# Attention's softmax division moved from the probabilities to the finished pair of heads

**Profiler page.** One profiled execution on the slowest core, in us unless ns is written; L12 is line 12 of the kernel. 1 busy time (PEld: TensorE's weight loads), 2 busy tenths in 40 slices (PEclk: granted clock), 3 DMA queues, 4 the chain that ended last, 5 costly groups with the idle time before them and its releaser, 6 DMA issues.

```text
span 3389.6 us, 47920 instructions
## 1 busy us (share of the span) xinstructions
PE 3334.5 (98%) x18368; PEld 2740.6 (81%) x18368; DVE 2094.2 (62%) x2991; ACT 1541.7 (45%) x2418; POOL 2007.8 (59%) x2336
## 2 busy tenths in 40 slices
PE   9999999999999999999999999999999999999999
PEld 8888868888888888758888886788788877888887
DVE  5556776644764477876645678326766685238667
ACT  4334554333533355575333547434444566334444
POOL 6555655555655557754665558555655676546664
PEclk9999999999999999999999999999999999999999
DMA  5223303233232412202332220123222210332321
GB/s 175 81 86 120 104 26 120 80 112 112 81 106 87 136 61 94 84 2 85 125 112 100 81 87 23 61 90 125 100 100 87 92 60 14 98 114 88 111 100 62
DMA packets 89267, 303.42 MB, mean 90 GB/s; under 512 B 10448, under 2 KB 15056, under 8 KB 88656
## 3 DMA queue, kind: packets, MB, share of 16 engines
q1 hardware_dynamic: 86928, 298.27, 26.0%
q10 hardware_dynamic: 2112, 2.10, 0.2%
HBM read 296.13 MB, written 2.10 MB: 88 GB/s over the span
## 4 chain that ended last, share of the span: by engine, by line
PE 44%; DVE 10%; issue 2%; POOL 1%; ACT 1%; DMA 0%; DVEq 0%; ACTq 0%; POOLq 0%
PE bank L426 8%; PE bank L427 8%; PE bank L428 8%; PE bank L983 3%; PE bank L985 3%; PE bank L984 3%; PE bank L1324 1%; DVE red L1347 1%; PE scores L1270 1%; PE bank L2437 1%; PE bank L1289 1%; PE bank L2438 1%; PE bank L2439 1%; POOL extra_lo L415 1%; DVE sqsum L584 1%
## 5 line engine op out<-in xcount | busy, mean ns | idle before, releaser
L415 POOL TENSOR_TENSOR w_lo<-w_raw,w_hi 128x256 fp32r<-128x256 f32 x1754 | 1380.2, 822 | 1048.8 <-ACT w_hi L388 798.4
L426 PE MATMUL bank<-xh,w_hi 128*128 128x512 f32 x2544 | 994.2, 391 | 4.1 <-issue 1.5
L428 PE MATMUL bank<-xh,w_lo 128*128 128x512 f32 x2544 | 988.6, 389 | 0.0
L427 PE MATMUL bank<-xl,w_hi 128*128 128x512 f32 x2544 | 988.4, 389 | 0.0
L388 ACT ACTIVATE w_hi<-w_raw 128x1024 fp32r<-128x1024 f32 (+2 forms) x485 | 498.9, 1039 | 672.4 <-DMA w_raw<-in_ffn_up 272.1
L426 PEld LDWEIGHTS bank<-xh,w_hi 128*128 128x128 f32 x2544 | 477.8, 188 | 103.8 <-issue 3.2
L428 PEld LDWEIGHTS bank<-xh,w_lo 128*128 128x128 f32 x2544 | 477.6, 188 | 99.8
L427 PEld LDWEIGHTS bank<-xl,w_hi 128*128 128x128 f32 x2544 | 477.9, 188 | 96.7 <-issue 0.5
L1106 DVE TENSOR_TENSOR y_tok<-y_tok,bank 128x512 f32<-128x512 f32 x232 | 157.5, 685 | 224.0 <-PE bank L985 224.0
L415 POOL TENSOR_TENSOR extra_lo<-extra_raw,w_hi 128x256 fp32r<-128x256 f32 x208 | 187.1, 932 | 138.9 <-ACT w_hi L388 119.4
L1140 DVE TENSOR_TENSOR work<-bank,sqsum 128x512 f32<-128x512 f32 x88 | 60.7, 690 | 268.1 <-PE bank L428 268.1
(11 more groups left out here) (460 smaller groups left out, 6170.9 us busy)
## 6 DMA issues: line engine op xcount, KB each, us to landing
w_raw<-in_ffn_up SPq DMA_DIRECT2D x176, 512.0 KB, 3.5
w_raw<-in_b_ffn_up SPq DMA_DIRECT2D x64, 512.0 KB, 3.6
extra_raw<-in_ffn_down SPq DMA_DIRECT2D x52, 512.0 KB, 4.5
w_raw<-in_b_gates SPq DMA_DIRECT2D x48, 512.0 KB, 3.5
extra_raw<-in_b_ffn_down SPq DMA_DIRECT2D x40, 512.0 KB, 4.6
w_raw<-in_od_in SPq DMA_DIRECT2D x33, 512.0 KB, 3.6
w_raw<-in_b_in SPq DMA_DIRECT2D x24, 512.0 KB, 3.8
w_raw<-in_ffn_down SPq DMA_DIRECT2D x20, 512.0 KB, 3.5
```

Source lines behind the costliest of these rows:

```text
L415: ins = pool.tensor_tensor(lo_of(g, part), raw_of(g, part), hi_of(g, part).bitcast(F32), ALU.subtract)
L426: pe.matmul(out, wh, hi, start=first, stop=False)
L427: pe.matmul(out, wh, lo, start=False, stop=False)
L428: return pe.matmul(out, wl, hi, start=False, stop=last)
```

**Starting point.**

| what | us |
|---|---|
| median of 3 runs | 3390.3 (3389.56 to 3391.41) |
| the profiled execution's own time | 3391.45 |
| its span in the trace | 3389.6 |
| TensorE busy / VectorE / ScalarE / GpSimd | 3334.5 / 2094.2 / 1541.7 / 2007.8 |
| GpSimd multiply of the probabilities (L1416), 88 of them, mean 1.721 | 151.3 |
| row maxima (L1347), 88 of them, mean 1.111 | 97.8 |
| first and last such GpSimd multiply, even mixer | starts at 439.6 and 491.9 |
| the same, first mix2 mixer | starts at 2047.7 and 2140.8 |
| the same, second mix2 mixer | starts at 2764.6 and 2858.5 |

**Task.**

```python
# even mixer: 12 query heads, 4 key/value heads, blocks of 128 queries, |q - k| <= 128, one sink logit per head
m = jnp.maximum(jnp.max(s, axis=-1, keepdims=True), sk)
p = jnp.exp(s - m)
denom = jnp.sum(p, axis=-1, keepdims=True) + jnp.exp(sk - m)
o = jnp.einsum('bnhgqk,bnkhd->bnqhgd', (p / denom).astype(v.dtype), vw)
...
# mix2: 8 grouped heads and 8 latent heads, all 512 keys for every block of 128 queries
sc = jnp.einsum('bqhgd,bkhd->bhgqk', qblk, k).astype(jnp.float32) * scale
p = jax.nn.softmax(sc, axis=-1).astype(v.dtype)
return jnp.einsum('bhgqk,bkhd->bqhgd', p, v)
```

**Modification.** The probabilities are no longer multiplied by the inverted sums. For each pair of heads VectorE writes the inverted sums of its four units as eight columns of a 128 x 32 tile, turns that tile in 32 x 32 blocks, and the SyncE queue stores the eight rows of 128 in DRAM (four transfers) and reads them back as a 128 x 512 tile in which all 64 rows of a head hold that head's inverted sums (two transfers, spread over the rows). VectorE multiplies the pair's finished output in PSUM by this tile, ScalarE rounds the product, and the rest is subtracted by GpSimd, for the last pair of a stretch by VectorE. The transfers stand in the queue of the weight loads, behind the loads issued ahead. In the even mixer the turns are now made in halves of 64 rows as in mix2, and so are the masks, whose identity and mask tiles get a form for each half; the even table is 128 columns wider. Not shown are the new tile views (`m_raw`, `ya_raw`, `yb_raw`), semaphores, and the column numbers of the table that move by 128.

```diff
@@ -204,6 +204,10 @@
         sb("fill", [P, 48])
+        inverse = sb("inverse", [P, 2, 32])
+        inverse_t = sb("inverse_t", [P, 2, 32])
+        norm_a = sb("norm_a", [P, S])
+        inverse_rows = nc.dram_tensor("inverse_rows", (2, 8, P), F32, kind="Internal").ap()
...
@@ -1269,34 +1278,27 @@
                                            stop=u["closes"] and p == last, skip_group_check=True)
-                    for side in range(2):
-                        for at, mask in u["masks"]:
-                            mm = pe.matmul(scores[g % 2][:, side, at:at + P], e_ident[:], e_mask[:, mask, :], start=False,
-                                           stop=True, skip_group_check=True)
+                    for at, mask in u["masks"]:
+                        for h in range(2):
+                            for side, rows in enumerate((slice(0, HD), slice(HD, P))):
+                                mm = pe.matmul(scores[g % 2][:, side, at:at + P], e_ident[rows, h, :], e_mask[rows, mask, h, :],
+                                               start=False, stop=h == 1, skip_group_check=True)
                     if not u["joint"]:
                         mm.then_inc(scores_ready, 1)
                 if 0 <= s - BEHIND < n:
                     u, g = units[s - BEHIND], c.units + s - BEHIND
-                    pe.wait_ge(probs_scaled, g + 1)
-                    if u["rows"]:
-                        if g:
-                            pe.wait_ge(copied_a, g)
-                            pe.wait_ge(copied_b, g)
-                        for side in range(2):
-                            for j in range(S // P):
-                                for t, rows in enumerate((slice(0, HD), slice(HD, P))):
-                                    at = (side * (S // P) + j) * HD
-                                    mm = pe.transpose(bank[TURNED + t][:, at:at + HD], pbuf[rows, g % 4, side, j * P:(j + 1) * P],
-                                                      ident[rows, rows])
-                                    if (side, j) == (1, S // P - 1):
-                                        mm.then_inc(turned_b if t else turned_a, 1)
-                    for side, (done, free) in () if u["rows"] else enumerate(((turned_a, copied_a), (turned_b, copied_b))):
-                        if g:
-                            pe.wait_ge(free, g)
+                    pe.wait_ge(probs_ready, g + 1)
+                    if g:
+                        pe.wait_ge(copied_a, g)
+                        pe.wait_ge(copied_b, g)
+                    for side in range(2):
                         for j in range(u["keys"] // P):
-                            mm = pe.transpose(bank[TURNED + side][:, j * P:(j + 1) * P],
-                                              pbuf[:, g % 4, side, j * P:(j + 1) * P], ident[:])
-                        mm.then_inc(done, 1)
+                            for t, rows in enumerate((slice(0, HD), slice(HD, P))):
+                                at = (side * (u["keys"] // P) + j) * HD
+                                mm = pe.transpose(bank[TURNED + t][:, at:at + HD], pbuf[rows, g % 4, side, j * P:(j + 1) * P],
+                                                  ident[rows, rows])
+                                if (side, j) == (1, u["keys"] // P - 1):
+                                    mm.then_inc(turned_b if t else turned_a, 1)
...
@@ -1315,7 +1317,7 @@
                     if u["n"] == 0 and hd >= 2:
-                        pe.wait_ge(head_split, hd - 1)
+                        pe.wait_ge(head_normed, hd - 1)
...
@@ -1328,10 +1330,8 @@
 
-            if not u["rows"]:
-                return turned[g % 2][:, t, 0:u["keys"]], bank[TURNED + t][:, 0:u["keys"]]
-            return (turned[g % 2][:].rearrange("p a (j t q) -> p (a j) t q", t=2, q=HD)[:, :, t, :],
-                    bank[TURNED + t][:].rearrange("p (j q) -> p j q", q=HD))
+            return (turned[g % 2][:, :, 0:u["keys"]].rearrange("p a (j t q) -> p a j t q", t=2, q=HD)[:, :, :, t, :],
+                    bank[TURNED + t][:, 0:u["keys"]].rearrange("p (a j q) -> p a j q", a=2, q=HD))
...
@@ -1342,8 +1342,6 @@
                     dve.wait_ge(scores_ready, g + 1)
-                    if g >= 4:
-                        dve.wait_ge(probs_scaled, g - 3)
...
@@ -1360,7 +1358,14 @@
                         ch.link(dve.tensor_tensor(r[:, 4:6], r[:, 4:6], r[:, 6:8], ALU.add))
-                    dve.reciprocal(r[:, 8:10], r[:, 4:6]).then_inc(sums_inverted, 1)
+                    hd = c.heads + u["head"]
+                    if u["n"] == 0 and hd >= 2:
+                        dve.wait_ge(inverse_stored[hd % 2], 64 * (hd // 2))
+                    if hd < 2:
+                        dve.wait_ge(pool_made, 3)
+                    ch.link(dve.reciprocal(inverse[:, hd % 2, 0:8].rearrange("p (a n) -> p a n", n=4)[:, :, u["n"]], r[:, 4:6]))
+                    if u["n"] == 3:
+                        dve.transpose(inverse_t[:, hd % 2, :], inverse[:, hd % 2, :]).then_inc(sums_turned, 1)
...
@@ -1370,13 +1375,17 @@
                     u, hd = units[e], c.heads + units[e]["head"]
-                    dve.wait_ge(head_rounded, hd + 1)
-                    dve.tensor_tensor(u["lo"], bank[HEADS[hd % 2]][:], u["hi"].bitcast(F32), ALU.subtract)\
-                       .then_inc(head_split, 1)
+                    dve.wait_ge(attended, c.units + e + 1)
+                    dve.wait_ge(inverse_spread[hd % 2], 32 * (hd // 2 + 1))
+                    dve.tensor_tensor(u["raw"], bank[HEADS[hd % 2]][:], u["norm"], ALU.mult).then_inc(head_normed, 1)
+                    if e == n - 1:
+                        dve.wait_ge(head_split, hd)
+                        dve.wait_ge(head_rounded, hd + 1)
+                        dve.tensor_tensor(u["lo"], u["raw"], u["hi"].bitcast(F32), ALU.subtract).then_inc(head_split, 1)
 
         def attend_act(act, c, units, turned, extra=()):
             n = len(units)
-            for s in range(n + BEHIND + 2):
+            for s in range(n + BEHIND + 3):
...
@@ -1399,22 +1408,44 @@
                     extra[s]()
-                e = s - BEHIND - 1
+                e = s - BEHIND - 2
                 if 0 <= e < n and units[e]["n"] == 3:
-                    u, g, hd = units[e], c.units + e, c.heads + units[e]["head"]
-                    act.wait_ge(attended, g + 1)
-                    act.activation(u["hi"], bank[HEADS[hd % 2]][:], ACT.Copy).then_inc(head_rounded, 1)
+                    u, hd = units[e], c.heads + units[e]["head"]
+                    act.wait_ge(head_normed, hd + 1)
+                    act.activation(u["hi"], u["raw"], ACT.Copy).then_inc(head_rounded, 1)
 
         def attend_pool(pool, c, units, extra=()):
 
-            for s, u in enumerate(units):
-                g = c.units + s
+            for s in range(len(units) + BEHIND + 1):
                 if s in extra:
                     extra[s]()
-                pool.wait_ge(sums_inverted, g + 1)
-                p = pbuf[:, g % 4, :, 0:u["keys"]]
-                pool.tensor_tensor(p, p, red[:, g % 4, 8:10].unsqueeze(2).broadcast_to([P, 2, u["keys"]]), ALU.mult)\
-                    .then_inc(probs_scaled, 1)
+                e = s - BEHIND - 2
+                if 0 <= e < len(units) - 1 and units[e]["n"] == 3:
+                    u, hd = units[e], c.heads + units[e]["head"]
+                    pool.wait_ge(head_rounded, hd + 1)
+                    pool.tensor_tensor(u["lo"], u["raw"], u["hi"].bitcast(F32), ALU.subtract).then_inc(head_split, 1)
+
+        def attend_sp(sp, c, units):
+
+            for u in units:
+                if u["n"] != 3:
+                    continue
+                hd = c.heads + u["head"]
+                h, nth = hd % 2, hd // 2 + 1
+                sp.wait_ge(sums_turned, hd + 1)
+                if nth > 1:
+                    sp.wait_ge(inverse_spread[h], 32 * (nth - 1))
+                for b in range(4):
+                    sp.dma_start(inverse_rows[h, :, 32 * b:32 * (b + 1)], inverse_t[32 * b:32 * b + 8, h, :])\
+                      .then_inc(inverse_stored[h], 16)
+                sp.wait_ge(inverse_stored[h], 64 * nth)
+                if hd:
+                    sp.wait_ge(head_normed, hd - u["apart"])
+                if u["ropes"]:
+                    sp.wait_ge(rope_split, len(ROPES) * (c.at("tables") + 1))
+                for side in range(2):
+                    sp.dma_start(u["norm"][side * HD:(side + 1) * HD, :], inverse_rows[h].rearrange("(a n) q -> a (n q)", a=2)[side:side + 1, :].to_broadcast([HD, S]))\
+                      .then_inc(inverse_spread[h], 16)
...
@@ -1433,11 +1464,12 @@
                         split=(rotated, j + 3) if n == 0 and j >= 4 else None,
-                        opens=True, closes=True, joint=None, head=j, rows=False,
+                        opens=True, closes=True, joint=None, head=j,
                         keys=(hi - lo + 1) * P, scale=HD ** -0.5, col=None, n=n, nsink=e_nsink[:, j, :],
```

(50 more changed lines are left out.)

**Effect.** The edit hardly moved the run time (+0.3%).

The changed kernel takes 3402.1 us (median of 8 runs, 3400.4 to 3402.9), the kernel before 3390.9 us beside it: ratio 1.003, 95% interval 1.002 to 1.0039. It is 11 us slower, where 19 us faster was forecast. The profiled executions have spans of 3398.6 us after and 3389.6 us before.

The account below looks back on a forecast made before the run. A loop through the engines other than TensorE was taken to pace attention units, with VectorE near its limit in the even mixer. Mix2 14 us plus even 5 us made 19 us: 3371 us, range 3360 to 3383.

Parts of the forecast that it names:

- off the path: Attention: the rest's subtraction on GpSimd, VectorE's 0.68 us multiply and the DRAM trip cost nothing, but about 1 us per stretch end.
- every unit above 2.4 us: Grouped attention units: 2.4 us undisturbed, then 2.9 us each; without the multiply, from about 2.75 to 2.45 us.
- 14 us in the two mix2 mixers: Both mix2 mixers: 5 us from grouped units and about 2 us from latent units in each, twice 7.
- the size of the hold: Longer grouped units: VectorE's 128x2 multiply takes 1.11 us, held until GpSimd's 1.89 us multiply of the probabilities is done.
- 16 grouped units: Grouped units of a mix2 mixer: about 2.75 to 2.45 us each, 5 us per mixer.
- 16 latent ones: Latent units of a mix2 mixer: TensorE sets more of their time, so they gain only about 2 us.
- 5 us for shorter holds and turns in halves: Even mixer, VectorE near its limit: an estimated 0.2 us in each of 24 units, 5 us.
- The trip through DRAM: Inverted sums through DRAM: begins four units, about 10 us, before its result is needed, so held to be off the path.
- The rival that the prediction named: Late DRAM trip holds next weights, 6 us in each of three stretches, half the gain kept: 3399 us; slower-outcome chance 0.05.
- about 1 us at the end of each stretch: Attention stretch ends: the one exception, about 1 us, to the added multiply and DRAM trip being off the path.

**Why the prediction was wrong.**

The change takes GpSimd's 88 multiplies of the probabilities by the inverted sums out of attention, divides the finished pair of heads instead, moves the subtraction of the pair's rest from VectorE to GpSimd, and halves the even mixer's turns. A gain of 19 us was forecast (3371 us, from 3390.3), and the kernel became 11 us slower: 3402.1 us against 3390.9 beside it. These 30 us between forecast and outcome fall into two halves: two costs of the change that the forecast had at nothing (15.3 us together), and a gain that was not there (4.1 us with these costs removed, in place of 19).

**The main cause of the slower kernel is the subtraction of the rest that moved to GpSimd.** The prediction counted it as off the path, and that step failed. It takes 1.28 us, on data that ScalarE has rounded just before, and in 12 of 19 cases it began late in VectorE's next row maximum. VectorE's small instruction behind that maximum, for which the exponentials wait, then took 1.01 or 0.88 us in the mix2 mixers and 1.12 us in the even one, where 0.16 is its time when free, and ended within 0.03 us of the subtraction's end. Above that free time these holds are 10.1 us together. With the subtraction only begun later, behind the next unit's small instructions, and nothing else changed, the kernel took 3393.7 us, 2.2 us above the kernel before in place of 11.2. These 9.0 us are as much as the whole gain of taking the multiplies away (8.1 us). The Trainium skill describes such a hold in "SBUF — State Buffer", section "SBUF: two separate sides": an instruction of GpSimd that reads SBUF and one of VectorE with two SBUF inputs take a shared pair of ports as an exclusive lock for the whole instruction. The traces of the grouped and even units agree: the row maxima and copies out of PSUM kept their 1.22 and 0.56 us beside the subtraction, and only the small SBUF instruction stretched. In the latent units the held instruction has one tensor input; that it is held too (0.88 us) is read from the trace.

**A second cost was overlooked.** The prediction has no term for it. After each reciprocal of the sums VectorE now waits for that instruction to be complete, so that its copy starts 0.20 us after the reciprocal's start and not 0.08. With this wait taken out of 66 of the 88 units the kernel took 3396.9 us, 5.8 us less against the kernel before. Put into a kernel that had no large multiply, the 88 waits cost 5 us. The two costs add up: with both removed the kernel took 3387.4 us, 15.3 us below the change as made and 4.1 us below the kernel before. On such waits the Trainium skill says in "VectorE: DVE Perf Modes", section "The DRAIN you can't avoid", that a chain of eight copies took the same time with and without a semaphore after each. For the two-column reciprocals of this kernel the measurement differs, with 0.12 us each, and it decides.

**The gain was over-sized.** The forecast took every unit above 2.4 us as one that the multiply had lengthened, which gave 14 us in the two mix2 mixers. With the multiply cut to 16 columns and all else as before, the kernel was 8.1 us faster and its two mix2 stretches 3.1 and 4.7 us shorter. The step that failed is the size of the hold. It was read off single instructions of 1.11 us, though the multiply began right behind the reciprocal and mostly ended about when the next row maximum did, so that the small instruction mostly took 0.16 to 0.5 us; the longest holds were those in which one of GpSimd's input subtractions had delayed the multiply or stood in its place. In the first mix2 mixer of the kernel before the small instructions had 10.9 us busy in 31, and 31 x 0.16 = 5.0 us are theirs in any case, so that the holds were 5.9 us. By the starts of the row maxima, and without the uneven second unit of each mixer, the multiply's cut gave 2.9 us in the 16 grouped units, where 5 were forecast, and 1.0 us in the 16 latent ones, where 2 were: 7.8 us in the two mixers in place of 14.

**The even mixer was paced by TensorE.** The forecast took VectorE, busy in 49.8 of 57 us, for its limit, and gave it 5 us for shorter holds and turns in halves. TensorE was busy in 54.2 of these 57 us, and from 450 to 485 us without a break. Shorter holds therefore gave nothing (58.0 us from first to last row maximum with the multiply cut, 57.9 before). In all four kernels with whole turns TensorE is busy in 35.00 of these 35 us, and the stretch takes 57.7 to 58.0 us. The turns in halves take work from TensorE (from 440 to 485 us its turns are busy for 14.4 us before and 10.5 us in the kernel free of both costs), and they gave some: with whole turns in place of halves, in the kernel free of both costs, the stretch was 57.7 and not 55.8 us, and the kernel 4.4 us slower, with an uncertainty of more than 4 us.

**What held.** The trip through DRAM was rightly held to be off the path: the reads land 2.9 us after their issue, and VectorE sat idle before the 22 multiplies that use them only for TensorE, five times. These are their lines in the kernel after:

```profile
L1380 DVE TENSOR_TENSOR ya_raw<-bank,norm_a x8: 679/681/683, 2071.9 to 2830.3; 128x512 f32<-128x512 f32 x8
L1380 DVE TENSOR_TENSOR m_raw<-bank,norm_a x6: 680/681/691, 455.9 to 503.4; 128x512 f32<-128x512 f32 x6
L1380 DVE TENSOR_TENSOR yb_raw<-bank,norm_a x4: 681/686/692, 2132.5 to 2872.3; 128x512 f32<-128x512 f32 x4
L1380 DVE TENSOR_TENSOR yb_raw<-bank,b_qr x4: 681/686/692, 2136.8 to 2879.9; 128x512 f32<-128x512 f32 x4
its engine sat idle before it (us, times) until:
  PE bank L1326: 16.7, 5
```

The rival that the prediction named, this trip coming late and its waits holding the weights, was therefore not the reason; that its time (3399 us) was near the measured one is chance. The forecast's own text also allowed about 1 us at the end of each stretch, and its sum left that out.

**What stays open.** The kernel with both costs removed is still 4.0 us above the one that only lacks the multiply, although it has the faster even turns. By the profiles 5.6 us of difference lie in its mix2 stretches (91.8 and 92.8 us against 89.9 and 89.1). GpSimd's subtractions of the inputs hold the small instructions there by 2.9 and 2.5 us above their free time, and by nothing in the kernel that lacks the multiply; each pair has a 0.21 us turn in 32 x 32 blocks and one wait more besides. No run told these apart, and none put the subtraction of the rest back on VectorE. Another 1.16 us is seen at the end of the even stretch in the kernel after, where the output projection waits for the rest of the fifth pair (subtraction from 495.57 to 496.83, first matmul at 496.94); it stays, with 1.16 us, in the kernel with both costs removed:

```profile
495.57 1.26 POOL L1426 TENSOR_TENSOR m_lo<-m_raw,m_hi 128x512 fp32r<-128x512 f32 x1 [7.92 <-ACT m_hi L1415]
...
496.94 0.47 PE L435 MATMUL bank<-m_hi,w_hi 128*128 128x512 f32 x1 [1.16 <-issue]
```

**What to carry to other kernels.**

Before work is moved to an idle GpSimd, look at what VectorE does when it will start: an instruction there is harmless beside VectorE's reads of PSUM, and costs up to its own length if it overlaps the start of a small SBUF instruction that others wait for. A long instruction in a good place (1.9 us, with a hold of 0.2 us on the mean, 5.9 us in 31) can cost less per instance than a shorter one in a bad place (1.28 us, with a hold of 0.7 to 0.96 us in 12 of 19 cases), and one wait that moves it is worth trying first. What a removal of holds can bring is to be sized by the stretched instructions' total above their free time, not by the longest single case, and it brings nothing where another engine is already full (TensorE in the even mixer, 35.00 of 35 us). Each wait that an engine sets on its own small instruction has to be counted by the number of units.

**What the runs showed of the hardware that was not expected.**

- VectorE's `TENSOR_SCALAR` on 128x2 elements in SBUF, with one tensor input, is held as well: 0.96 us at 2115.74 in the kernel after, until GpSimd's subtraction from 2115.39 ended (2116.67). A reciprocal of the same size was not: in the kernel before, one at 2078.10 took 0.16 us beside a GpSimd subtraction that ran from 2078.03 to 2079.33.
- A wait of VectorE for its own 128x2 reciprocal costs 0.12 us at the next instruction's start (0.20 against 0.08 us after the reciprocal's), and about half of that in the kernel's time where all 88 units have it.
- Turning 128 x 32 elements in 32 x 32 blocks takes VectorE 0.21 us; four stores of 8 rows and two spread reads of them take the weights' queue 1.3 us and 1.1 to 1.3 us to issue, and no instruction of VectorE was seen to wait for them.
